# ScalarE takes gate, value and half of the query and key copies in the MLA blocks prepared beside few attention steps

### Which function is being tuned?

```python
h = rmsnorm(x, norm_in_g)
cq, ckv, kr, gate_mla, ... = split_in(h @ w_in)
q = (rmsnorm(cq, q_norm_g) @ w_uq).reshape(b, s, 8, 64 + 32)     # nope + rope
kv = (rmsnorm(ckv, kv_norm_g) @ w_ukv).reshape(b, s, 8, 64 + 64) # k_nope, v
q_rope, k_rope = rope(q[..., 64:], pos), rope(kr, pos)
o = causal_attention(q, k_nope, k_rope, v)                       # 8 heads, 2048 keys
y_a = (o * silu(gate_mla)) @ w_mla_br
```

### Which lines change?

A block is "light" if it is block 0 or is prepared beside 16 or 32 attention steps: blocks 0, 1, 2, 5 and 6. In light blocks ScalarE copies all gate and value units, and the odd head's half (PSUM partitions 64 to 127) of each query and key unit; VectorE keeps the even half. Waits on a copied unit then go to ScalarE's signal, VectorE's, or both. In ScalarE's queue the copy of a query unit stands ahead of the sum of squares (`stats`) of the block after, and the last gate copy ahead of the Sin.

```diff
+                def light(b):
+                    return b == 0 or (b - 1) % 4 < 2
+                def copied(b, *u):
+                    if light(b) and u[0] in ("G", "V"):
+                        return [proj_ca.at(b, *u)]
+                    if light(b) and u[0] in ("Q", "N"):
+                        return [proj_ca.at(b, *u), proj_cp.at(b, *u)]
+                    return [proj_cp.at(b, *u)]
...
                         def project(b, u, w, col, width):
-                            o = take((b, u), (kr_mul.at(b, 4) if u[0] == "R" else proj_cp.at(b, *u)))
+                            o = take((b, u), *([kr_mul.at(b, 4)] if u[0] == "R" else copied(b, *u)))
...
                         def after(b, u):                      # ScalarE
                             kind, c = u
+                            if light(b) and kind in ("Q", "N"):
+                                dst = qT[b % 2] if kind == "Q" else kT[:, :, slot(b) * 128:slot(b) * 128 + 512]
+                                act.wait_ge(*proj_ps.at(b, *u))
+                                act.copy(out=dst[0:64, 2 * c + 1, :], in_=ps[bank[b, u]][64:128, :]).then_inc(*proj_ca.mark(b, *u))
                             if kind == "Q" and b + 1 < 8:
                                 stats(b + 1, c)
...
-                            elif u == ("G", 3):
+                            elif light(b) and kind == "V":
+                                act.wait_ge(*proj_ps.at(b, *u))
+                                act.copy(out=V[:, slot(b, c), :, 0:3:2, :],
+                                         in_=ps[bank[b, u]].rearrange("p (i two d) -> p i two d", two=2, d=64)).then_inc(*proj_ca.mark(b, *u))
+                            if light(b) and kind == "G":
+                                act.wait_ge(*proj_ps.at(b, *u))
+                                act.wait_ge(*free_slot(b, u))
+                                act.copy(out=low[:, low_slot(u), :], in_=ps[bank[b, u]][:]).then_inc(*proj_ca.mark(b, *u))
+                            if u == ("G", 3):
...
                             dve.wait_ge(*proj_ps.at(b, *u))  # VectorE
+                            if light(b) and kind in ("G", "V"):
+                                return
...
-                                dve.tensor_copy(out=dst[0:64, 2 * c, :], in_=ps[bank[b, u]][0:64, :])
-                                dve.tensor_copy(out=dst[0:64, 2 * c + 1, :], in_=ps[bank[b, u]][64:128, :]).then_inc(*proj_cp.mark(b, *u))
+                                ins = dve.tensor_copy(out=dst[0:64, 2 * c, :], in_=ps[bank[b, u]][0:64, :])
+                                if not light(b):
+                                    ins = dve.tensor_copy(out=dst[0:64, 2 * c + 1, :], in_=ps[bank[b, u]][64:128, :])
+                                ins.then_inc(*proj_cp.mark(b, *u))
```

### Where does the old version spend its time?

One profiled execution on the slowest core, in us unless ns is written; L12 is line 12 of the kernel. 1 busy time (PEld: TensorE's weight loads), 2 busy tenths in 40 slices (PEclk: granted clock), 3 DMA queues, 4 the chain that ended last, 5 costly groups with the idle time before them and its releaser, 6 DMA issues. The chain is left out here.

```text
span 1820.5 us, 26517 instructions; the slowest of 8 cores (1811.0 to 1820.5 us)
## 1 busy us (share of the span) xinstructions
PE 1430.4 (79%) x6984; PEld 637.3 (35%) x6984; DVE 878.5 (48%) x1297; ACT 828.4 (46%) x1186; POOL 405.7 (22%) x569
## 2 busy tenths in 40 slices
PE   3676778787776877759999928998999999999742
PEld 1232333333233333324444413444444444444321
DVE  4656464537565543115655532455445545555432
ACT  2253748586536577825454412333333433343221
POOL 1112121212223212111111111223322332232210
PEclk9686989998879899979999959999999999999976
DMA  9313020302030005089112014213222131212110
GB/s 197 59 60 93 7 93 7 93 7 75 25 93 13 35 10 87 7 151 184 53 36 71 13 49 141 73 50 106 87 72 96 55 114 51 96 50 73 28 48 36
DMA packets 44283, 122.66 MB, mean 67 GB/s; under 512 B 7263, under 2 KB 19824, under 8 KB 41072
## 3 DMA queue, kind: packets, MB, share of 16 engines
q1 hardware_dynamic: 27360, 96.89, 16.1%
q0 software_dynamic: 16784, 24.10, 8.1%
HBM read 102.98 MB, written 33.69 MB: 75 GB/s over the span
## 5 line engine op out<-in xcount | busy, mean ns | idle before, releaser
L564 ACT ACTIVATE pT<-ps 128x1024 bf16<-128x1024 f32 (+1 forms) x320 | 279.3, 892 | 205.7 <-PE ps L360 180.5
L376 PE MATMUL ps<-pT,V 128*128 128x512 bf16 (+3 forms) x640 | 189.4, 373 | 28.1 <-ACT dn L553 18.2
L272 PE MATMUL ps<-hT,wreg 128*128 128x512 bf16 (+1 forms) x640 | 183.9, 407 | 27.6 <-DVE hT L616 10.2
L360 PE MATMUL ps<-qT,kT 96*128 96x512 bf16 (+3 forms) x640 | 185.5, 373 | 16.6 <-ACT pT L564 15.2
L1176 PE MATMUL ps<-wreg,wP 128*128 128x512 bf16 x512 | 122.6, 383 | 21.1 <-DMA wreg<-hu 21.1
L1338 ACT ACTIVATE sa<-ps 128x512 bf16<-128x512 f32 x128 | 75.9, 593 | 126.1 <-PE ps L1176 72.3
L1226 PE MATMUL ps<-wpg,x1nT 128*128 128x512 bf16 x512 | 122.9, 396 | 5.6 <-ACT x1nT L1358 5.6
L1406 DVE TENSOR_TENSOR t<-ps,sa 128x512 bf16<-128x512 f32 x128 | 85.4, 685 | 82.7 <-PE ps L1181 55.0
L670 DVE TENSOR_TENSOR pT<-pT,tri 128x256 bf16<-128x256 bf16 x128 | 37.6, 296 | 178.4 <-ACT pT L564 178.3
L798 PE MATMUL ps<-hTG,wreg 128*128 128x512 bf16 x512 | 119.9, 379 | 2.7 <-DVE qt L999 2.6
L469 POOL TENSOR_TENSOR dn<-dn,sg 128x512 f32<-128x512 f32 x32 | 36.7, 1148 | 381.5 <-ACT dn L556 381.1
(11 more groups left out here) (165 smaller groups left out, 2452.2 us busy)
## 6 DMA issues: line engine op xcount, KB each, us to landing
xt<-x SPq DMA_DIRECT2D x32, 512.0 KB, 7.1
xtP<-x SPq DMA_DIRECT2D x32, 512.0 KB, 4.1
out<-xtP SPq DMA_DIRECT2D x32, 512.0 KB, 2.9
hu<-hT SPq DMA_DIRECT2D x8, 1024.0 KB, 4.8
hTG<-hu SPq DMA_DIRECT2D x8, 1024.0 KB, 6.7
wreg<-hu SPq DMA_DIRECT2D x4, 2048.0 KB, 9.4
hu<-hu SPq DMA_DIRECT2D x4, 2048.0 KB, 9.7
hu<-ua POOLq DMA_DIRECT2D x32, 128.0 KB, 2.1
```

The costliest lines, as they stand in the source:

```text
L272: ins = pe.matmul(ps[o][0:width, :], lhsT=w[:, k, col:col + width], rhs=hT[:, k, :], start=k == 0, stop=k == 7)
L360: ins = pe.matmul(ps[o][:, c0:512], lhsT=kT[0:96, 2 * i + hh, T * 128:(T + 1) * 128], rhs=qT[b % 2][0:96, 2 * i + hh, c0:512], start=True, ...
L376: ins = pe.matmul(ps[4 + hh][:, c0:512], lhsT=V[:, T, i, hh:hh + 2, :].rearrange("p a d -> p (a d)"), rhs=pT[f % 3][:, hh, c0:512], start= ...
L564: act.activation(out=pT[f % 3][:, :, c0:512], in_=big[:, 2 * (f % 2):2 * (f % 2) + 2, c0:512], func=AF.Exp, scale=SCALE).then_inc(*prob.ma ...
```

### How long did it take before?

| quantity | value |
|---|---|
| time, median of 3 (range) | 1824.81 us (1824.39 to 1830.05) |
| profiled execution, its own time | 1822.44 us |
| its span, slowest core (all cores) | 1820.5 us (1811.0 to 1820.5) |
| granted TensorE clock, cores | 0.907 to 0.912 of full |
| busy: PE, DVE, ACT, POOL | 79%, 48%, 46%, 22% |
| DVE copy of 128x512 gates (L624), one | 0.689 us |
| ACT reading 64x512 of PSUM (L553), one | 0.59 us |

### What was expected?

VectorE was taken to hold TensorE in the key and value stretch, with most of about 5 us a block saved lost to waiting for rotated queries. Terms summed to -4 us, 1820.5 us, 8 in 10 between 1808 and 1828.

### Did it help?

Change in run time: +0.83%.

The kernel became slower: 1839.34 us against 1824.60 us, a ratio of 1.0083 with a 95% interval of 1.0051 to 1.0114, or some 15 us.

What follows compares the result with a forecast made beforehand.

Steps and rivals of the forecast that it cites:

- the terms of the forecast: Query units, copied and squared on ScalarE: 1.6 us lost in block 0, 0.5 us in each other light block.
- This chain: From query units to next block's first score: rotated queries take 16 DMA issues, some 10 us, landing 1.8 us after issue.
- its strongest upside: Rotated-query chain also shortens as VectorE's queue empties: five blocks give up to 17 us, 1808 us.
- the sum: Light blocks: +1.6 us in block 0, -2.5 in 1, -3 in 5, about nothing in 2 and 6: -4 us.
- the room in block 2: Block 2, between the rotated queries' landing and the first score: about half a microsecond.
- block 5's 3 us: Block 5, counted as repeating block 1 or 2: a gain of 3 us in the sum.
- The strongest slower case: ScalarE's queue delays query units and rotated queries by 1.6 us in five blocks: 1833 us; slower at all 0.15.

### Why was the prediction wrong?

**What was forecast and what came.** The forecast was 1820.5 us, 0.2% faster, with 1808 to 1828 us as the range. The change made the kernel 0.83% slower, about 15 us.

**The main cause.** Taking copies off VectorE brought its normalisations closer together, and they starve the GpSimd instruction that rotates the queries (it gets no turn while they run), on which the next block's first score waits. In block 1 the next normalisation started 1.07 us behind that instruction before and 0.37 us behind it after; the instruction took 1.26 us before and 4.84 us after. The time from the issue of the rotated key to that of the rotated queries grew from 5.54 to 9.11 us in block 1, 7.53 to 10.41 in block 2, 5.53 to 9.10 in block 5 and 7.53 to 8.78 in block 6 (medians of the cores), 11.3 us in sum. With every copy where the change put it, but the normalisations moved behind the value units, these times were 5.5 to 6.6 us and the kernel took 1824.1 us, a ratio to before of 0.9997: the 0.86 points that this returned, uncertain by some 0.3, are the larger share of what went wrong. The move also freed the key copies that stood behind normalisations. In block 0, whose rotated queries were not held up, this alone brought nothing: TensorE waited 6.7 to 7.1 us instead of 2.9 to 3.1 for the same landing.

**The second cause.** The forecast had ScalarE's query halves cost 1.6 us in block 0 and 0.5 us in each other light block. In block 0 the cost was 4.7 us: the time from the store of its transposed activations to the issue of its rotated key was 44.92 against 40.20 us. In the other four the same time changed by -0.8 to +1.3 us. In block 0 the third query unit waited 4.07 us for its bank, because ScalarE's first half copy stood behind a table load, the Sin and the Silu, which themselves began only after the last gate copy (the table load at 57.22 us, before at 53.36). During this wait the granted clock fell, and the eight matmuls of the next unit took 2.83 us instead of 1.89. With the queries alone given back to VectorE, block 0 took 39.8 us and the kernel 1829.5 us, a ratio of 1.0032. This is 0.51 points, about 9 us, uncertain by some 0.3 points or 6 us; the terms of the forecast come to 3.6 us, so this term was right in sign and mis-sized, by 3.1 us in block 0.

The matmuls of that unit and the clock in block 0, timeline and windows, first of the kernel before, then of the kernel after (columns of a window: stretch, then length, busy times of PE, weight loads, DVE, ACT, POOL, the clock, DMA share, GB/s):

```profile
63.15 1.89 PE L272 MATMUL ps<-hT,wreg 128*80 128x512 bf16 x8 [0.61 <-DVE qT L654]
59.00:63.00 4.00, 2.42 (x9) 0.66 (x9) 3.90 (x6) 4.00 (x6) 0.73 (x2) 1.00 0.01 2
```

```profile
65.27 2.83 PE L284 MATMUL ps<-hT,wreg 128*80 128x512 bf16 x8
59.00:60.00 1.00, 0.00 (x0) 0.00 (x0) 0.00 (x0) 1.00 (x2) 0.00 (x0) 1.00 0.00 0
61.00:62.00 1.00, 0.00 (x0) 0.00 (x0) 0.00 (x0) 0.97 (x3) 0.00 (x0) 0.50 0.00 0
61.00:65.00 4.00, 2.69 (x6) 0.57 (x6) 0.68 (x1) 3.97 (x9) 0.94 (x3) 0.50 0.00 0
```

With no matmul from 59 to 62 us, 2.4 GHz (1.00) became 1.2 GHz (0.50).

**The step that failed.** The forecast said that the first score waits for the rotated queries, that there were about 3 us of room in block 1 and half a microsecond in block 2, and that little of a shorter key stretch would reach the end. This chain was right, and TensorE did come to wait on it, 2.47 and 6.32 us in those blocks. It then took the chain's length as fixed but for the query units, and even put its strongest upside on it shortening "as VectorE's queue empties". So the step between the rotated key and the rotated queries, which is GpSimd's rotation, stood in the sum at nothing; it grew by 11.3 us in four blocks. The forecast looked at VectorE as a queue and not as a neighbour of GpSimd. The trace before had the sign of it: the second rotation, the same instruction as the first, took 2.24 us where it lay beside a normalisation of 1.28 us, and the first, beside half copies, 1.26 us.

Two smaller slips in the sum changed nothing: counted from the end of the issues, as in block 1, the room in block 2 was 0.03 us and not half a microsecond, and block 5's 3 us left out the 0.5 us that its query units were to lose.

The normalisation on VectorE reads two SBUF tensors, and GpSimd's rotation reads SBUF. The Trainium skill, page "SBUF — State Buffer", section "Who interferes with whom", states that a VectorE instruction with two SBUF inputs contends with a GpSimd instruction that reads SBUF, and that one with at most one SBUF input, outside some modes, does not. The traces agree: 4.84 us beside normalisations, 1.26 us beside copies out of PSUM.

**What was right.** VectorE held the key and value stretch. Up to the first load of the GLA pass, TensorE waited 31.3 us for VectorE's key copies before and 24.2 us after. Where the two delays were removed, with gates, values and odd key halves still on ScalarE, it waited 11.1 us for them and the kernel took 1813.7 us, a ratio of 0.9946 and a gain of about 10 us. But there TensorE waited 16.6 us for the rotated queries to land instead of 0.9, and it was idle about as long as before (220.1 against 218.3 us): as the forecast said, what the stretch saved did not reach the end as shorter waits. The gain lies in the clock, which the forecast did not speak of: 161.6 us at 1.2 GHz instead of 199.6, and matmuls of 549.4 us in all instead of 560.6.

**The strongest slower case.** It was named as query units late on ScalarE by 1.6 us in five blocks, 1833 us. It had the smaller of the two causes; the rotation was not in it.

**What stays open.** The odd key halves alone on ScalarE produced the same 9.1 us from the issue of the rotated key to that of the rotated queries in blocks 1 and 5, and yet the kernel took 1821.4 and 1822.7 us, not slower than before. So the starved rotation does not by itself make the kernel slower: up to the GLA pass TensorE was idle 10.9 us longer than before, but its matmuls took 11.7 us less, with 170.7 us at 1.2 GHz instead of 199.6. With gates and values on ScalarE too, and the queries on VectorE, the kernel took 1829.5 us, and the GLA pass began 7.4 us later than with the key halves alone (785.10 against 777.68 us), spread over stages of under 2 us each. TensorE's idle time was the same there (227.7 against 229.2 us); its busy time was 6.9 us longer, with 192.7 us at 1.2 GHz instead of 170.7. No run tells why the lower clock lasted longer there; with the rotation free, the same gate and value copies cost nothing that shows.

### What carries over to other kernels?

Before taking work off an engine, ask what of its remaining work will now run closer together, and what runs beside that: here a copy out of PSUM was also the pause in which GpSimd got its turn. Look for the same instruction with two durations in the trace before (1.26 and 2.24 us), since it names the collision that a faster neighbour will make longer. A copy that frees a PSUM bank should not go behind a table load and a 1.9 us activation of an in-order queue, even when that engine is idle on average. And compare busy time and granted clock as well as waits: the best kernel here waited as long as the one before and gained 11.2 us of matmul time.

### What did the runs show of the hardware?

- GpSimd's 128x512 rotation (two SBUF inputs) and VectorE's 128x1024 normalisation (two SBUF inputs and a scalar) do not run at the same time; one waits until the other is done. Alone they take 1.26 and 1.27 us. In the six kernels, 352 rotations that overlapped a normalisation took 2.2 to 5.1 us, and each ended 1.12 to 1.42 us after the end of a normalisation, which is a whole rotation: what it had of the time before counted for nothing. In block 2 after the change (timeline of the slowest core) a rotation had two pauses of 0.52 and 0.53 us between one normalisation and the next, and still ended 1.13 us behind the third:

```profile
237.59 1.27 DVE L619 SCALAR_TENSOR_TENSOR hn<-xt,stM,gin_bc 128x1024 bf16<-128x1024 f32 x1
238.50 5.07 POOL L479 TENSOR_TENSOR qr<-low 128x512 bf16<-128x512 f32 x1
...
239.38 1.27 DVE L619 SCALAR_TENSOR_TENSOR hn<-xt,stM,gin_bc 128x1024 bf16<-128x1024 f32 x1
...
241.18 1.26 DVE L619 SCALAR_TENSOR_TENSOR hn<-xt,stM,gin_bc 128x1024 bf16<-128x1024 f32 x1
```

- Who waits hung on the head start. Rotations whose start in the profile lay up to 0.38 us ahead of a normalisation waited for it; with 0.53 and 0.71 us the rotation took its usual 1.26 to 1.31 us and the normalisation was longer, 1.82 us in block 0 after the change:

```profile
76.68 1.26 POOL L479 TENSOR_TENSOR qr<-low 128x512 bf16<-128x512 f32 x1 [2.73 <-DVE low L677]
77.21 1.82 DVE L619 SCALAR_TENSOR_TENSOR hn<-xt,stM,gin_bc 128x1024 bf16<-128x1024 f32 x1
```

  The Trainium skill, page "SBUF — State Buffer", section "Who interferes with whom", has the shared ports as an exclusive lock, with the order of issue deciding who waits. The traces agree on the lock. On the order they agree only if a rotation asks for the ports 0.38 to 0.53 us after the start that the profile shows, an estimate from those two head starts; and no run tells why a waiting rotation misses one pause of 0.5 us and gets the next, as in block 1 at 154.29 us.
- The collision costs VectorE too: in block 1 the third normalisation took 1.95 us and ended 1.07 us after the first rotation, and the mask of 0.29 us took 1.34 us beside the second rotation (start 156.70).
- Behind a wait TensorE's clock was lower also outside the light blocks. On the slowest core after the change the first score of block 7 waited 4.61 us for the rotated queries. The rows of that core, waits in the timeline and then windows with the columns as above:

```profile
709.48 1.01 PE L374 MATMUL ps<-qT,kT 96*128 96x512 bf16 x2 [4.61 <-DMA qT<-qr]
```

```profile
710.00:720.00 10.00, 8.99 (x27) 3.22 (x26) 1.38 (x2) 7.40 (x9) 3.05 (x3) 0.54 1.05 152
720.00:730.00 10.00, 9.98 (x47) 4.18 (x45) 1.17 (x4) 9.36 (x12) 0.00 (x0) 1.00 0.74 111
```

In the 10 us behind the wait the granted clock was 0.54, which is mostly the lower level of 1.2 GHz, with 27 matmuls in them against 47 in the next 10, at 2.4 GHz.
